# Moving the first piece of the second modulation product ahead of the first gate product

## What was changed

In the order of loads the four units of `mod2_0` come right behind `mod1`, ahead of the two gate slabs; in TensorE's order the product of `mod2_0` comes ahead of the first gate product, in place of behind `a_val_0`. The product's bank is held until `mod2_1` adds its half to it, so the two rows of the second modulation become two groups of their own, and `a_val` is placed on the same four banks as `a_gate`. No work is added or taken away.

```diff
         add("mod1", fours(w_mod, (0,)))
+        add_mod2(0)
         add_slab("a_gate_0", w_in, C)
         add_slab("a_gate_1", w_in, C + 1)
-        add_mod2(0)
         add_slab("a_val_0", w_in, 0)
...
-        PE_ORDER = ("mod1", "a_gate_0", "a_gate_1", "a_val_0", "mod2_0", "a_val_1", "mod2_1", "v_0", "mod2_2", "v_1",
+        PE_ORDER = ("mod1", "mod2_0", "a_gate_0", "a_gate_1", "a_val_0", "a_val_1", "mod2_1", "v_0", "mod2_2", "v_1",
...
-        for name, n in (("cols", 1), ("wsT", 2), ("mod1", 1), ("mod1T", 1), ("hT", 4), ("a_gate", 4), ("a_val", 4),
-                        ("mod2", 2), ("v", 4), ("u", 4), ("mod2T", 2), ("g_a", 4), ("g_b", 4), ("mix", 4),
+        for name, n in (("cols", 1), ("wsT", 2), ("mod1", 1), ("mod1T", 1), ("hT", 4), ("mod2_row0", 1), ("a_gate", 4)):
+            group(name, n)
+        group("a_val", 4, align=first_group["a_gate"] % BANKS)
+        for name, n in (("mod2_row1", 1), ("v", 4), ("u", 4), ("mod2T", 2), ("g_a", 4), ("g_b", 4), ("mix", 4),
...
+            mod2_part(0)
             feature_major_early("a_gate_0", "a_gate", h_parts, 0, lambda h: pe.wait_ge(h_low, 2 + 2 * h))
             feature_major_early("a_gate_1", "a_gate", h_parts, 2)
             feature_major_early("a_val_0", "a_val", h_parts, 0)
-            mod2_part(0)
             feature_major_early("a_val_1", "a_val", h_parts, 2)
             mod2_part(1)
```

More of the change, by code:

```diff
@@ L403, in build @@
             sizes[name] = nxt - g0
-        sizes["gateT"] = 1
+        sizes["gateT"], sizes["a_gate"] = 1, 4
         for name in names:
@@ L1001, in modulation_half @@
             def modulation_half(name, n0, r, kq):
-                g = G(name, r)
+                g = G(name) if r is None else G(f"{name}_row{r}")
                 if kq == 0:
@@ L1020, in modulation_rows @@
                 for r in range(rounds):
-                    emptied(pe, G(name, r))
+                    emptied(pe, G(name) if name == "mod1" else G(f"{name}_row{r}"))
                     transposed(G(name + "T", r), [(mod_row[:, r, i * P:(i + 1) * P], i * P) for i in range(4)])
             pe.wait_ge(cond_ready, 1)
-            modulation_half("mod1", first_unit["mod1"], 0, 0)
+            modulation_half("mod1", first_unit["mod1"], None, 0)
             to_features("hT", tok(2), xn_ready, 0)
-            modulation_half("mod1", first_unit["mod1"] + 4, 0, 1)
+            modulation_half("mod1", first_unit["mod1"] + 4, None, 1)
             modulation_rows("mod1", 1)
@@ L1641, in modulation_row @@
             def modulation_row(r):
-                g = G("mod2", r)
+                g = G(f"mod2_row{r}")
                 full(act, g)
```

## The computation

```python
mod = cond @ w_mod[l] + b_mod[l]
sh1, sc1, g1, sh2, sc2, g2 = split(mod, 6)
h = layer_norm(x) * (1 + sc1) + sh1
z = h @ w_in + b_in
a_val, a_gate, sgu, g_a, g_b = split(z)
ya = causal_depthwise_conv(a_val * sigmoid(a_gate), conv_w) + conv_b   # 31 taps
...
x = layer_norm(ALPHA * x + g1 * y, ...)       # y: the mixer's output
h = layer_norm(x) * (1 + sc2) + sh2           # into the experts
```

## Where the time went without the edit

| | |
|---|---|
| time, median of 3 runs | 2158.49 us (2153.45 to 2159.33) |
| the profiled execution | 2157.81 us, span 2156.1 us |
| TensorE matmul busy | 1956.4 us (91%) |
| VectorE busy | 914.4 us (42%) |
| ScalarE busy | 456.6 us (21%) |
| DMA over the span | 581.37 MB, 270 GB/s; 360 GB/s in the first 54 us |

### Its profile

How to read it: one execution, slowest core, us unless ns; L and a number is a source line. 1 busy time by engine, 2 the same in 40 slices (tenths; PEclk the granted TensorE clock), 3 DMA queues, 4 the chain that set the end, 5 groups by cost and what they waited for, 6 DMA issues and landing times. The chain is left out here.

```text
span 2156.1 us, 28523 instructions
## 1 busy us (share of the span) xinstructions
PE 1956.4 (91%) x10917; PEld 1229.7 (57%) x10918; DVE 914.4 (42%) x1463; ACT 456.6 (21%) x525; POOL 68.4 (3%) x123
## 2 busy tenths in 40 slices
PE   4999896999998989999988999779997898889997
PEld 2759764433333334333333343369986887868986
DVE  3799544111111111111111111366545887875554
ACT  2223101000000000000000000124532443324541
POOL 2000002000000000000000000000000000020000
PEclk9999997999999999999999999989999999999999
DMA  9694834959999999899999786464554420054551
GB/s 360 235 329 138 300 137 176 406 211 422 422 422 422 421 423 421 337 422 422 421 422 421 323 375 282 187 207 160 176 199 154 154 99 1 2 182 147 194 188 67
DMA packets 143588, 581.37 MB, mean 270 GB/s; under 512 B 10504, under 2 KB 12536, under 8 KB 94265
## 3 DMA queue, kind: packets, MB, share of 16 engines
q1 hardware_dynamic: 135824, 563.12, 67.1%
q0 software_dynamic: 3040, 11.02, 1.6%
q10 hardware_dynamic: 4649, 6.17, 0.8%
HBM read 579.23 MB, written 1.05 MB: 269 GB/s over the span
## 5 line engine op out<-in xcount | busy, mean ns | idle before, releaser
L1153 PE MATMUL bank<-ring,area 128*64 128x512 f32 x2048 | 461.4, 599 | 28.5 <-DMA ring<-in_w_gu 27.9
L1153 PEld LDWEIGHTS bank<-ring,area 128*64 128x64 f32 x2048 | 144.4, 137 | 327.6 <-issue 236.7
L895 PE MATMUL bank<-area_r,ring_r 128*128 128x256 f32 x992 | 284.6, 287 | 9.5 <-DVE area_r L2029 7.1
L897 PE MATMUL bank<-area_r,ring_r 128*128 128x256 f32 x992 | 282.9, 285 | 0.0
L898 PE MATMUL bank<-area_r,ring_r 128*128 128x256 f32 x992 | 282.8, 285 | 0.0
L288 DVE TENSOR_TENSOR ring_r<-ring,ring_r 128x2048 fp32r<-128x2048 f32 x90 | 206.1, 2292 | 176.6 <-ACT ring_r L285 176.1
L2297 DVE TENSOR_SCALAR area<-bank 128x512 f32<-128x512 f32 x36 | 24.9, 692 | 542.5 <-PE bank L1153 542.5
L285 ACT ACTIVATE ring_r<-ring 128x2048 fp32r<-128x2048 f32 x92 | 175.9, 1913 | 207.5 <-PE bank L898 188.8
L895 PEld LDWEIGHTS bank<-area_r,ring_r 128*128 128x128 f32 x992 | 192.8, 194 | 12.1 <-DVE area_r L2029 7.3
L1191 PE MATMUL bank<-area 128*64 128x512 f32 x864 | 192.5, 594 | 0.5 <-DVE area L2311 0.5
L897 PEld LDWEIGHTS bank<-area_r,ring_r 128*128 128x128 f32 x992 | 192.7, 194 | 0.5 <-issue 0.5
(11 more groups left out here) (331 smaller groups left out, 2048.5 us busy)
## 6 DMA issues: line engine op xcount, KB each, us to landing
ring<-in_w_gu SPq DMA_DIRECT2D x256, 1024.0 KB, 21.2
area<-in_w_dn SPq DMA_DIRECT2D x96, 1024.0 KB, 21.5
ring<-in_mlp_w SPq DMA_DIRECT2D x64, 1024.0 KB, 5.4
ring<-in_w_dn SPq DMA_DIRECT2D x32, 1024.0 KB, 19.9
ring<-in_w_in SPq DMA_DIRECT2D x24, 1024.0 KB, 6.2
ring<-in_gdn_w_in SPq DMA_DIRECT2D x16, 1024.0 KB, 5.5
area<-in_w_mod SPq DMA_DIRECT2D x12, 1024.0 KB, 8.8
ring<-in_w_mod SPq DMA_DIRECT2D x8, 1024.0 KB, 17.2
```

The lines of the kernel that those rows point to most:

```text
L895: ins = mm(out_, a_[0], b_[0], start=start, stop=False)
L897: mm(out_, a_[0], b_[1], start=False, stop=False)
L1153: ins = mm(bk[hf * BLK:(hf + 1) * BLK, :], x(kt), block_u[:, c:c + BANK], start=False, stop=kt == ND - 1)
```

## On the chip

About level: a run takes 0.32% more time than it did.

The changed kernel takes 2165.05 us in the median of 14 runs (2158.28 to 2168.32); the kernel before, in the same comparison, 2157.85 us (2153.45 to 2162.65). The ratio is 1.0032 with a 95% interval of 1.002 to 1.0043: slower by 6.9 us (4.3 to 9.3), worked out from the ratio.

What follows compares the result with a forecast made beforehand. Loads were taken to bound the first 50 us: the gate product starts some 10.5 us later, about 7 us remain after the moved product, 6 to 6.5 us after the shorter wait, giving 2165 us, range 2160 to 2170 us.

Steps and rivals of the forecast that it cites:

- The main mechanism: At the start: four moved units go ahead of the first gate unit, which lands near 48 us instead of near 36 us.
- The start of the gate product, 10.5 us later: TensorE's first gate product was to start near 56 us instead of 45.11 us, some 10.5 us later.
- The step that the gate product follows 7.9 us behind the first split: ScalarE and VectorE split before writing h, so TensorE's gate product follows the first split by 7.9 us.
- 3.05 us for a unit: Load queue: eight units issued from 18.79 to 43.20 us, about 3.05 us each; the gate unit lands near 33 + 5 x 3.05 = 48 us.
- About 7 us of delay at the end of the second value slab: TensorE: the moved product, 3.64 us, leaves its place behind the first value slab, so about 7 us of delay remain.
- The wait of 2.85 us shrinks to one or two: TensorE's wait for the next modulation piece's loads, 2.85 us, shrinks to one or two, no longer waiting for the moved piece's slots.
- the 6 to 6.5: Delay in us left on TensorE after the shorter wait for the next modulation piece, going through to the experts.
- VectorE's room: VectorE's taps start 10.5 us later but ended 2.39 us early against TensorE, with small waits to give up; binding would give 2169 us.
- The way to no slowdown: Loads at full rate, gate only 8 us late, next piece without wait at full clock: about 3 us, 2161 us; same 0.43.

## Looking back

### Why the prediction was right, and where its sum was off

The forecast was 2165 us, slower, because the four moved loads push back the first gate unit (the first half of the weights of `a_gate_0`), the whole start follows it, and TensorE gets back only the moved product and a part of a later wait. The time was 2165.05 us, 6.9 us over the kernel before by the ratio (4.3 to 9.3), and 6.2 us of delay show in the trace where the first `v` slab starts, the product behind `mod2_1`. The main mechanism holds. Two terms of the sum were off in opposite directions and cancelled, so that the number came out this close is partly luck.

**The main cause.** With the change the 4 MB of the moved piece are loaded ahead of the first gate unit, in a stretch where the load engines are busy without a gap (387 GB/s from 34 to 54 us). That unit's split starts at 46.49 us in place of 37.24 us, and the gate product at 54.37 in place of 45.11 us. With the loads alone moved the gate product started at 54.35 us and the kernel took 2165.23 us, 1.0038 of before: the loads make the delay, not the product in front of the gate. With the product alone moved the kernel took 2167.85 us, since TensorE then stood 16.63 us before a product whose loads came later.

**What carries the delay on.** The late gate by itself would not have cost the 6.2 us that reach the first `v` slab. The loads of the next modulation piece (`mod2_1`, needed behind the second value slab, `a_val_1`) stand in SyncE's queue behind the second `v` slab's units, which wait for a slot that the last split of the value slabs frees; with the late gate they go out at 90.11 us in place of 85.88. TensorE waits 4.29 us for them, and runs part of the product behind the wait at half clock. With those loads issued ahead of the second `v` slab, and the gate product still as late (54.31 us), the `v` slab started at 105.64 us against 105.70 in the kernel before the change, and the time was 1.0009 of it (0.9995 to 1.0023). The 9.2 us of delay at the gate are covered there by the moved product (3.6 us), the old wait (2.85 us), the product behind it at full clock (1.7 us), and, for most of the rest, a gate product that began with 3.6 us at half clock in place of 5.3.

**The start of the gate product, 10.5 us later: it was 9.26.** The step that the gate product follows 7.9 us behind the first split was right: 7.88 us, against 7.87 before. It was said to follow because ScalarE and VectorE take the first split ahead of the writing of `h`. With `h` first on both engines the gate product started at 51.14 us and the kernel took 2159.04 us, so this order is 3.2 us of the start. In the kernel before nothing stood still by it: ScalarE's split at 37.24 us has no wait ahead of it, so the unit had landed by then. That both engines stand still until it has landed, as the description of the kernel before says, holds for the changed kernel (9.09 us on ScalarE) and not for that one. What was off is the landing. The prediction took 3.05 us for a unit from the times of issue; from the product of the first modulation at 33.05 us to the split at 46.49 us five units landed in 13.44 us, 2.69 us each. A unit of 1.05 MB in 2.69 us is 390 GB/s, and the windows show 387 GB/s from 34 to 54 us. The Trainium skill's page "DMA: Bandwidth & Descriptors", section "Where 436 GB/s comes from", puts the limit of memory for one core at about 358 GB/s, half of the 716 GB/s of a stack that two cores share; by that figure a unit would take 2.9 us, an estimate. The trace, with one core running, does not agree: 2.69 us.

**"About 7 us of delay at the end of the second value slab": it was 5.00.** The slab ended at 97.58 us before and at 102.58 us after (the start of the next product less the wait ahead of it). Of the 2 us, 1.2 us are the smaller delay at the gate. Some 0.5 us more, an estimate, come from a term that the sum did not have: the gate product begins at half clock, and that lasted 5.3 us in the kernel before and 4.2 us in the changed one (granted clock 0.69 from 45 to 54 us before, 0.75 from 54.3 to 63 us after); half of the difference is the 0.5 us. With the loads alone moved it lasted 4.4 us, and the first value slab ended 8.8 us late with a gate start 9.24 us late.

**"The wait of 2.85 us shrinks to one or two": it grew to 4.29.** This wait is TensorE's, for the loads of the next modulation piece. By the forecast's own figures the shrinking is worth 0.85 to 1.85 us, and 7 less that is 5.2 to 6.2 us and not the 6 to 6.5 that it gives. It was right that these loads no longer wait for the moved piece's slots, but the gain was read as if the queue ahead of them were empty. Before, 4.6 us lay between the issue of the last `v` unit and theirs, in which that unit's bytes came in (263 and 260 GB/s from 82 to 86 us, 1.05 MB in all), and their product started 14.55 us after their issue (85.88 to 100.43). With the change they are issued right behind it, and it takes 16.76 us (90.11 to 106.87). With the loads alone moved, where the gap is back, it takes 14.52 us (94.68 to 109.20). So 5.00 + 1.44 - 0.23 = 6.21 us remained (the wait's growth, and a product 0.23 us shorter), beside the 6 to 6.5 us of the forecast.

**VectorE's room.** That VectorE's 31 taps of the convolution would not bind was right: behind them VectorE waited 2.40 us for TensorE, as before (2.39), though they began 8.8 us late (its first line on the value product is at 89.58 us against 80.82). It was right by less than it seemed: with the next piece's loads ahead of the second `v` slab, this wait for TensorE vanished.

**The way to no slowdown** that was named, 2161 us with faster loads, a wait that is gone and the next piece at full clock, did not come with the change (2165.05 us). Its last two parts are what the reordered loads brought about.

That the banks were grouped anew was not tried by itself. It stands in the kernel with the next piece's loads ahead as well, where no delay is left at the first `v` slab, and no wait for a bank shows among TensorE's in the first 240 us of the changed kernel.

### What to carry to other kernels

Where loads are issued in one order and bound the start, moving a product into an idle stretch moves its bytes too, and they push back whatever is loaded behind them; price the move by the unit that the next engine waits for by name. Then follow the delay to the next wait in the queue of loads: a load without a wait of its own still leaves behind the loads issued ahead of it, and here it was this queue order, not the late gate product, that decided how much of 9.3 us got through (6.2 us, or nothing with the next loads moved ahead). A program order that takes a split of a not yet landed unit ahead of work that is ready makes no engine stand still while the unit is early, and costs as soon as it comes late (3.2 us of the start of the gate product here).

### What the runs showed of the hardware

A short wait cost TensorE more than its length: the same product of 32 matmuls took 3.57 us at a granted clock of 1.00 without a wait, and 5.04 to 6.25 us behind waits of 2.82 to 4.57 us in the five other kernels; in the kernel before and the changed one (5.27 and 5.04 us) the mean granted clock over wait and product was 0.79 and 0.82. The Trainium skill's page "TensorE: Matmul & The Clock Gate", section "What's actually happening", says that the engine is throttled by default and that activity releases the throttle. The trace agrees in this: one product lost 1.5 to 2.7 us.

Executions of one and the same kernel lie up to 14 us apart (2152.79 to 2166.63 us with `h` written ahead of the first split). In the profiled pair the router's 32 matmuls took 3.93 us in one and 7.01 us in the other, at a granted clock of 0.91 and 0.50. A change of 6 us is seen clearly only in the shift of the traces.
